# First norm, its transposes and its planes taken by token tile, and the first weight split moved to another engine

## The chip, the cores and the metric

The kernel runs on one core of one Trainium2 chip. The metric is the device time of one execution in microseconds; lower is better. Three executions of the kernel before took 936.32, 938.23 and 940.99 us, with a median of 938.23 us.

## What is computed

One inference step of a decoder layer for 512 prompt tokens and 64 sample tokens (8 sequences of 8 tokens), 576 tokens of 1024 channels in all. The part that the change touches is the beginning:

```python
def rmsnorm(x, g):
    x32 = x.astype(jnp.float32)
    y = x32 * lax.rsqrt(jnp.mean(x32 * x32, -1, keepdims=True) + EPS) * g.astype(jnp.float32)
    return y.astype(x.dtype)

z = rmsnorm(x, g_mix_pre)
pieces = jnp.split(z @ w_in, cuts, axis=-1)   # q, six k/v rows, gates, GLU input, merge gates
```

Behind it come native sparse attention over the prompt and over a paged cache (16 pages of 128 rows, with a learned compression "phi" of blocks of keys and values), a convolution module with 31 taps on the GLU output, the merge of both, an output projection, a second norm and a gated MLP. Everything is computed in float32.

## The kernel before

**Layout.** The 576 tokens are five token tiles: four of 128 rows and one of 64 (`ROWS`). The projection wants channels on partitions, so the normed tokens are transposed on PE. A product in float32 is made of three matmuls with operands split into a high plane (rounded to the matmul's format) and a low plane (the rest): for the tokens these are `zh` and `zl`, for a weight tile `wh` and `wl`. Both planes of a weight tile come from `raw`: ACT copies it to `wh` (`hi`, L829) and DVE subtracts (`lo`, L1252).

**Slots.** The program is a row of weight slots `s`, two buffers deep. In slots 0 to 35 PE does `tile(...)` (L1691 to L1693): 2 halves of 288 tokens, 8 chunks of channels each, 3 matmuls each, 48 in all. A slot waits for `lo_done`, that is for its weight's low plane. The weight DMAs are issued by SP (L571 to L583 at the beginning): five token tiles first, then weight tile 0, weight tile 1, and every later one when the buffer's last split is done.

**The beginning.** ACT first issues nine small parameter loads (L815 to L822), then squares and sums each token tile as it lands (L836) and takes the root (L841); DVE makes mean, epsilon and reciprocal (L1263, L1266) and multiplies the tile by it (L1270). When all five tiles are normed, PE turns them chunk by chunk (L1726): for each of the 8 channel chunks five transposes into one of four pairs of PSUM banks. The gain of the norm is a column of `par`, which PE has transposed from the parameter rows (L1713 to L1716); ACT multiplies by it while it makes `zh` (L851), DVE while it makes `zl` (L1279). A PSUM pair is used again when its low plane is made, and PE starts slot 0 when all 8 chunks are done and the convolution's history (`scv`, L1736) is turned.

**The pages.** After each of slots 0 to 7 PE turns two cache pages, `past(2s)` and `past(2s+1)` (L1748). POOL loads them: `load_page(n)` is a value load of the page number and four DMAs (L674 to L677), with three page buffers, so page n waits until page n - 3 is turned. POOL's list in order: page numbers, `ident` (ready with L665), pages 0 to 2, the attention masks (memsets L653 and selects L658, up to L712), the phi loads for keys (L718) and four bias loads (L724), pages 3 to 15, and from there work that waits for slots 8 and later.

Of the kernel before, what the change touches and what calls it, by code (L numbers as in the profile page):

```python
# [18 lines left out]
F32 = mybir.dt.float32  # L19
# [7 lines left out]
P = 128  # L27
# [173 lines left out]
def build_layer(nc, x_prompt, x_sample, cache_kv, state_kv_win, state_conv, state_ffn, page_table,  # L201
# [6 lines left out]
    with ctx:  # L208
# [20 lines left out]
        sq_x = at("sq_x", [P, TT, D], F32, A)  # L229
# [56 lines left out]
        gffn = at("gffn", [P, D], F32, J - 512)  # L286
        assert FV + TT * D + 3 * 1024 <= I and J - 512 + D <= K - TT * D and C + 2 * FF <= E
# [39 lines left out]
        bphi = small("bphi", [P, 3])  # L327
# [30 lines left out]

        def sem(name):
            return ctx.enter_context(nc.semaphore(name))  # L360
# [19 lines left out]
        rs_step = sem("rs_step")  # L380
# [188 lines left out]
        def _(sp):  # L569
            for i in range(4):  # L570
                sp.dma_start(x[:, i, :], x_prompt[0, i * P:(i + 1) * P, :]).then_inc(x_in[i], 16)  # L571
            sp.dma_start(x[0:NS, 4, :], xs_v).then_inc(x_in[4], 16)
# [12 lines left out]
            for c in range(CT):  # L585
                col_tile(S_GLU + 2 * c, w_in_v, OFF_GLU + CH + c * P)
                col_tile(S_GLU + 2 * c + 1, w_in_v, OFF_GLU + c * P)
# [58 lines left out]
        def _(pool):  # L646
# [31 lines left out]

            load_page(0)
# [40 lines left out]

            load_phi(w_phi_k, 0)
# [3 lines left out]
            for n in range(3, NPG):  # L725
                load_page(n)
# [84 lines left out]
        def _(act):  # L811
            for counted in (u_ev[0], u_ev[1]):
                act.sem_inc(counted, AHEAD)
            v = ffn_conv_w[0].rearrange("w (t p) -> (w t) p", p=P)
            act.dma_start(par_raw[:, 0, :], v[0:P, :]).then_inc(par_in, 16)  # L815
            act.dma_start(par_raw[0:P_CW - P, 1, :], v[P:P_CW, :]).then_inc(par_in, 16)
            act.dma_start(par_raw[P_CW - P:P_FB - P, 1, :], conv_w[0].rearrange("w (t p) -> (w t) p", p=P))\
                .then_inc(par_in, 16)
            for vec, col in ((ffn_conv_b, P_FB), (conv_b, P_CB), (g_mix_pre, P_GPRE), (g_ffn_pre, P_GFFN),
                             (conv_ln_g, P_LNG), (conv_ln_b, P_LNB)):  # L820
                rows = vec[0].rearrange("(t p) -> t p", p=P)
                act.dma_start(par_raw[col - 2 * P:col - 2 * P + rows.shape[0], 2, :], rows).then_inc(par_in, 16)  # L822
# [9 lines left out]
            for t in range(TT + 1):  # L832
                if t < TT:
                    m = ROWS[t]
                    act.wait_ge(x_in[t], 16)
                    nc.scalar.activation(sq_x[0:m, t, :], x[0:m, t, :], ACT.Square,  # L836
                                         accum_out=ss[0:m, t:t + 1]).then_inc(sq_done, 1)
                if t >= 1:
                    m = ROWS[t - 1]
                    act.wait_ge(rs_step, 2 * t)  # L840
                    nc.scalar.activation(rstd[0:m, t - 1:t], ss[0:m, t - 1:t], ACT.Sqrt).then_inc(rs_ok, 1)  # L841
            for hf in range(2):
                act.dma_start(scv[0:4 * HIST, hf, :], state_conv[0, 4 * hf:4 * hf + 4].rearrange("b t c -> (b t) c"))\
                    .then_inc(scv_in, 16)
            hi(0)
            hi(1)
            act.wait_ge(par_ok, 2)
            act.wait_ge(sq_done, TT)
            for k in range(KT):
                act.wait_ge(z_full, k + 1)  # L850
                nc.scalar.activation(zh[:, k, :], pf[:, 1024 * (k % 4):1024 * (k % 4) + NT], ACT.Copy,  # L851
                                     scale=par[:, P_GPRE + k:P_GPRE + k + 1]).then_inc(zhi_ok, 1)
# [395 lines left out]
        def _(dve):  # L1248
# [6 lines left out]
            for counted in (m_ok, cv_step, h_ok):  # L1255
                dve.sem_inc(counted, AHEAD)
            nc.vector.memset(ext[:, :, 0:HIST], 0.0).then_inc(ext0, 1)

            for t in range(TT + 1):
                if t < TT:  # L1260
                    m = ROWS[t]
                    dve.wait_ge(sq_done, t + 1)
                    nc.vector.tensor_scalar(ss[0:m, t:t + 1], ss[0:m, t:t + 1], 1.0 / D, EPS, ALU.mult, ALU.add)\  # L1263
                        .then_inc(rs_step, 1)
                    dve.wait_ge(rs_step, 2 * t + 1)
                    nc.vector.reciprocal(ss[0:m, t:t + 1], ss[0:m, t:t + 1]).then_inc(rs_step, 1)  # L1266
                if t >= 1:
                    i, m = t - 1, ROWS[t - 1]
                    dve.wait_ge(rs_ok, i + 1)
                    nc.vector.tensor_scalar(x[0:m, i, :], x[0:m, i, :], rstd[0:m, i:i + 1], None,  # L1270
                                            ALU.mult).then_inc(xn_ok, 1)
# [4 lines left out]
            lo(0)  # L1276
            for k in range(KT):
                dve.wait_ge(zhi_ok, k + 1)
                nc.vector.scalar_tensor_tensor(zl[:, k, :], pf[:, 1024 * (k % 4):1024 * (k % 4) + NT],  # L1279
# [407 lines left out]
        def _(pe):  # L1687
# [29 lines left out]
            def turn_x(src, full, taken):  # L1717

                for k in range(KT):
                    if k == 3:  # L1720
                        pe.wait_ge(par_ok, 2)
                    if k >= 4:
                        pe.wait_ge(taken, k - 3)
# [531 lines left out]
```

## Time and profile before

| | |
|---|---|
| three runs | 936.32, 938.23, 940.99 us |
| profiled execution | 940.48 us |
| its span, first to last instruction | 938.7 us |
| PE busy | 908.2 us, 97% |
| DVE, ACT, POOL busy | 570.8, 408.3, 223.8 us |
| HBM traffic | 78.71 MB read, 7.18 MB written |

The engines are PE (TensorE matmul; PEld is its weight load), DVE (VectorE), ACT (ScalarE), POOL (GpSimd) and SP (SyncE); a q behind the name is the engine's queue, which issues DMAs. A line such as L1691 is a line of the kernel file before. Times inside the trace are microseconds from the start of the span; "landing" is the time from the issue of a DMA to its last byte.

### The profile page before, as it was taken

Reading aid. Unit: us, or ns where it says so; the run is one execution under the profiler, and the core shown is the slowest. Engines: PE = TensorE matmul, PEld = TensorE weight load, DVE = VectorE, ACT = ScalarE, POOL = GpSimd, SP = SyncE. Lnnn points to the kernel's source line nnn. Section 1 sums busy time; section 2 is a strip of 40 time slices with the busy share of each in tenths; the row PEclk is TensorE's granted clock in tenths of the full one; section 3 lists DMA queues with packets and bytes.
Section 4 is the critical chain, followed back from the end, with each engine's and each line's share of the span. In section 5 each row is a group of like instructions: output and inputs, shape, how many; then the busy total and the mean of one; then the engine's idle time right before and its main releaser. Section 6 shows DMA issues by size and latency. Waiting matters only on the chain.

```text
span 938.7 us, 17652 instructions
## 1 busy us (share of the span) xinstructions
PE 908.2 (97%) x6657; PEld 836.2 (89%) x6657; DVE 570.8 (61%) x1072; ACT 408.3 (43%) x775; POOL 223.8 (24%) x285
## 2 busy tenths in 40 slices
PE   3999999999999999999999999999999999999996
PEld 2899999999788878889889999999999999888885
DVE  4356689898566774467476767666667666123225
ACT  5333254545454544632354555445555444223112
POOL 6454234554433533132100110111110111000000
PEclk9999999999999999999999999999999999999999
DMA  9556543432200000262421332232332222222222
GB/s 246 124 170 214 141 91 72 117 86 69 55 25 1 25 24 29 63 191 86 148 53 45 90 89 81 76 89 69 87 89 79 77 89 83 97 85 89 85 73 102
DMA packets 111618, 84.59 MB, mean 90 GB/s; under 512 B 13570, under 2 KB 98442, under 8 KB 111496
## 3 DMA queue, kind: packets, MB, share of 16 engines
q1 hardware_dynamic: 104512, 65.64, 24.6%
q0 software_dynamic: 4624, 15.19, 5.8%
q10 hardware_dynamic: 2426, 2.98, 1.1%
q8 instruction: 38, 0.62, 0.3%
q14 instruction: 18, 0.15, 0.0%
HBM read 78.71 MB, written 7.18 MB: 92 GB/s over the span
## 4 chain that ended last, share of the span: by engine, by line
PE 88%; DVE 7%; DMA 2%; ACT 2%; issue 1%; SPq 0%; DVEq 0%; ACTq 0%
PE ps L1691 24%; PE ps L1693 23%; PE ps L1692 23%; DVE yc L1309 4%; PE ps L1987 2%; PE ps L1964 2%; DMA raw<-in_w_in_dram 2%; PE ps L1924 2%; DVE wl L1252 2%; PE ps L2098 1%; PE ps L2100 1%; PE ps L1762 1%; PE ps L1927 1%; PE ps L1748 1%; PE ps L1930 1%
## 5 line engine op out<-in xcount | busy, mean ns | idle before, releaser
L1691 PE MATMUL ps<-z,wh 128*128 128x288 f32 x704 | 208.6, 296 | 0.5 <-DVE z L1572 0.5
L1692 PE MATMUL ps<-z,wh 128*128 128x288 f32 x704 | 207.7, 295 | 0.0
L1693 PE MATMUL ps<-z,wl 128*128 128x288 f32 x704 | 207.0, 294 | 0.0
L1252 DVE TENSOR_TENSOR wl<-raw,wh 128x1024 fp32r<-128x1024 f32 (+1 forms) x67 | 88.0, 1314 | 157.0 <-ACT wh L829 156.9
L1691 PE MATMUL ps<-zh,wh 128*128 128x288 f32 (+1 forms) x560 | 174.8, 312 | 3.4 <-ACT g L1016 2.2
L829 ACT CAST wh<-raw 128x1024 fp32r<-128x1024 f32 (+1 forms) x67 | 69.6, 1040 | 236.6 <-PE ps L1693 126.7
L1692 PE MATMUL ps<-zl,wh 128*128 128x288 f32 (+1 forms) x560 | 166.1, 297 | 0.0
L1693 PE MATMUL ps<-zh,wl 128*128 128x288 f32 (+1 forms) x560 | 166.1, 297 | 0.0
L1693 PEld LDWEIGHTS ps<-z,wl 128*128 128x128 f32 x704 | 132.5, 188 | 0.0
L1691 PEld LDWEIGHTS ps<-z,wh 128*128 128x128 f32 x704 | 131.9, 187 | 0.6 <-issue 0.6
L1692 PEld LDWEIGHTS ps<-z,wh 128*128 128x128 f32 x704 | 132.1, 188 | 0.0
L1309 DVE SCALAR_TENSOR_TENSOR yc<-ext,par,yc 128x512 f32<-128x512 f32 (+1 forms) x180 | 114.9, 705 | 0.0
L1691 PEld LDWEIGHTS ps<-zh,wh 128*128 128x128 f32 (+1 forms) x560 | 105.1, 188 | 6.4 <-ACT g L1016 2.5
L1692 PEld LDWEIGHTS ps<-zl,wh 128*128 128x128 f32 (+1 forms) x560 | 105.2, 188 | 0.5
L1693 PEld LDWEIGHTS ps<-zh,wl 128*128 128x128 f32 (+1 forms) x560 | 104.9, 187 | 0.5
L1204 ACT CAST wh<-raw 128x1024 fp32r<-128x1024 f32 x44 | 46.2, 1051 | 132.2 <-PE ps L1693 132.2
L790 POOL TENSOR_TENSOR hs<-cv 128x512 f32<-128x512 f32 x22 | 28.3, 1284 | 292.3 <-DVE cv L1644 292.3
L1644 DVE SCALAR_TENSOR_TENSOR cv<-u,par,cv 128x592 f32<-128x592 f32 x88 | 73.4, 834 | 12.8 <-DVE cv L1640 0.2
L1621 DVE TENSOR_TENSOR wl<-raw,wh 128x1024 fp32r<-128x1024 f32 x44 | 53.8, 1222 | 32.3 <-ACT wh L1204 32.3
L1027 ACT ACTIVATE probs<-ps,nmax 128x512 f32<-128x512 f32 (+5 forms) x76 | 39.0, 516 | 78.2 <-PE ps L1964 58.1
L741 POOL TENSOR_TENSOR yc<-yc,cprod 128x576 f32<-128x576 f32 x30 | 54.9, 1829 | 64.3 <-ACT cprod L922 62.1
L1691 PE MATMUL ps<-wh,hp 128*128 128x512 f32 x176 | 69.1, 392 | 0.0
(305 smaller groups left out, 1626.2 us busy)
## 6 DMA issues: line engine op xcount, KB each, us to landing
raw<-in_w_up_dram SPq DMA_DIRECT2D x44, 512.0 KB, 3.8
raw<-in_w_in_dram SPq DMA_DIRECT2D x30, 512.0 KB, 4.2
raw<-in_w_down_dram SPq DMA_DIRECT2D x22, 512.0 KB, 3.6
raw<-in_w_out_dram SPq DMA_DIRECT2D x8, 512.0 KB, 3.5
page<-in_cache_kv_dram POOLq DMA_DIRECT2D x16, 192.0 KB, 2.9
x<-in_x_prompt_dram SPq DMA_DIRECT2D x4, 512.0 KB, 5.6
raw<-in_w_in_dram SPq DMA_DIRECT2D x8, 256.0 KB, 3.4
raw<-in_w_attn_out_dram SPq DMA_DIRECT2D x16, 128.0 KB, 3.0
```

The lines of the kernel that those rows point to most:

```text
L741: nc.gpsimd.tensor_tensor(yc[:, CT - 1, :], yc[:, CT - 1, :], cprod[:, l % 3, :], ALU.add)\
L790: nc.gpsimd.tensor_tensor(hs[:, 0:SEQ], cv[:, 0, 0:SEQ], cv[:, 1, 0:SEQ], ALU.mult)\
L829: nc.scalar.copy(wh[:, s % 2, 0:n], raw[:, s % 2, 0:n]).then_inc(hi_done, 1)
L1027: nc.scalar.activation(probs_at[n % 4][:, 0:width(n)], ps[:, n % 3, 0:width(n)], ACT.Exp, bias=nmax[:, n:n + 1], accum_out=esum[:, n:n + 1 ...
L1204: nc.scalar.copy(wh[:, b, :], raw[:, b, :]).then_inc(hi_done, 1)
L1252: nc.vector.tensor_tensor(wl[:, s % 2, 0:n], raw[:, s % 2, 0:n], wh[:, s % 2, 0:n].bitcast(F32), ALU.subtract).then_inc(lo_done, 1)
L1309: nc.vector.scalar_tensor_tensor(dst, src, w, dst, ALU.mult, ALU.add)\
L1621: nc.vector.tensor_tensor(wl[:, b, :], raw[:, b, :], wh[:, b, :].bitcast(F32), ALU.subtract)\
L1644: nc.vector.scalar_tensor_tensor(cv[:, j, :], u[:, j, l:l + CEXT], par[:, bass.ds(t + P_FW + l * 2 * FT, 1)], cv[:, j, :], ALU.mult, ALU.a ...
L1691: nc.tensor.matmul(out, ah, bh, start=start, stop=False)
L1692: nc.tensor.matmul(out, ah, bl, start=False, stop=False)
L1693: return nc.tensor.matmul(out, al, bh, start=False, stop=stop)
```

## The change

- The gain of the first norm is loaded as `gpre`, the same 1024 values on all 128 partitions, and DVE multiplies a token tile by the root and by the gain in one instruction. ACT's root takes mean and epsilon as scale and bias (`bphi` column 3), with one early dummy root. `zh` and `zl` are then a plain copy and a plain subtraction, made per token tile.
- SP issues: token tile 0, `gpre`, tiles 1 and 2, weight tile 0, tiles 3 and 4, weight tile 1, the nine parameter loads and the two history loads (both from ACT's queue before), then the other weight tiles.
- PE turns 8 chunks of one token tile at a time. It first does 40 transposes of `ident` onto itself into a bank that slot 0 overwrites, and 4, 3 and 20 more behind tiles 0, 1 and 2. Slot 0's first half (tokens 0 to 287) starts with three tiles; tiles 3 and 4 are turned after its fourth chunk, and parameters and history ahead of its second half.
- Weight tile 0 is split on POOL, ahead of pages 0 to 2.
- On POOL, pages 3 to 5 are loaded behind the masks and ahead of phi, and pages 6 to 15 behind phi and the biases.

```diff
@@ sync
+            x_tile(0)
+            sp.dma_start(gpre[:, :], g_mix_pre[0].partition_broadcast(P)).then_inc(gpre_in, 16)
+            x_tile(1)
+            x_tile(2)
...
+            col_tile(S_GLU, w_in_v, OFF_GLU + CH)
+            x_tile(3)
+            x_tile(4)
+            col_tile(S_GLU + 1, w_in_v, OFF_GLU)
...
@@ gpsimd
+            pool.wait_ge(raw_in[0], raw_value(0))
+            pool.wait_ge(pool_init, init[0])
+            nc.gpsimd.tensor_copy(wh[:, 0, 0:1024], raw[:, 0, 0:1024]).then_inc(hi_done, 1)
+            pool.wait_ge(hi_done, 1)
+            nc.gpsimd.tensor_tensor(wl[:, 0, 0:1024], raw[:, 0, 0:1024], wh[:, 0, 0:1024].bitcast(F32),
+                                    ALU.subtract).then_inc(lo_done, 1)
             load_page(0)
             load_page(1)
             load_page(2)
...
+            for n in range(3, 6):
+                load_page(n)
             load_phi(w_phi_k, 0)
...
-            for n in range(3, NPG):
+            for n in range(6, NPG):
                 load_page(n)
@@ scalar
+            act.wait_ge(eps_ok, 1)
+            nc.scalar.activation(bphi[:, 4:5], bphi[:, 3:4], ACT.Sqrt)
+            square_x(0)
+            square_x(1)
+            square_x(2)
+            z_high(0)
+            z_high(1)
+            z_high(2)
+            square_x(3)
+            square_x(4)
+            act.wait_ge(hi_done, 1)
             hi(1)
+            z_high(3)
+            z_high(4)
@@ vector
+            for t in range(3):
+                recip_x(t)
+                norm_x(t)
+            z_low(0)
+            z_low(1)
+            z_low(2)
+            dve.wait_ge(lo_done, 1)
+            for t in (3, 4):
+                recip_x(t)
+                norm_x(t)
+            z_low(3)
+            z_low(4)
+            lo(1)
@@ tensor
+            def warm(n):
+
+                for _ in range(n):
+                    nc.tensor.transpose(ps[:, 0, 0:P], ident[:, :], ident[:, :])
...
+            warm(40)
+            for i in range(3):
+                pe.wait_ge(xn_ok, i + 1)
+                turn_x(i)
+                warm(4 if i == 0 else 3 if i == 1 else 20)
...
+                elif s == 0:
+
+                    pe.wait_ge(z_ok, 3)
+                    for k in range(KT):
+                        if k == KT // 2:
+                            turn_late()
+                        w = (whk[:, 0, k, :], wlk[:, 0, k, :])
+                        three(pair(0, 0, HALF), w, (zh[:, k, 0:HALF], zl[:, k, 0:HALF]), k == 0, k == KT - 1)
+                    turn_state()
+                    tile(0, 0, 0, KT, z, halves=(1,)).then_inc(slot_used, 1)
```

`turn_late` waits for the norm of tiles 3 and 4 and for low planes 1 and 2 (their PSUM pairs are used again). `turn_state` waits for low plane 3, turns the parameters (they go to `par_ok`), waits for the history and for all five low planes, and turns the history.

## Rows read from the trace of the kernel before

**Rows 1.** The page, its part on the chain that ended last, by engine.
```profile
PE 88%; DVE 7%; DMA 2%; ACT 2%; issue 1%; SPq 0%; DVEq 0%; ACTq 0%
```
**Rows 2.** Busy time by stretch: PE, PEld, DVE, ACT, POOL, granted clock, DMA share, GB/s.
```profile
20.00:30.00 10.00, 6.99 (x28) 4.92 (x28) 7.47 (x10) 5.66 (x9) 8.64 (x22) 1.00 0.48 106
```
**Rows 3.** The chain in order of time, up to 31 us: start, length, what.
```profile
4.19 14.90 DMA raw<-in_w_in_dram
...
21.71 5.45 PE ps L1726 x20
```
**Rows 4.** PE's wait totals (us, times, longest); then PE's timeline (start, us, instruction).
```profile
PEld ps L1726 <- issue: 2.7, 8, 0.3
...
30.35 0.59 PE L1691 MATMUL ps<-zh,wh 128*128 128x288 f32 x1
...
35.02 0.29 PE L1692 MATMUL ps<-zl,wh 128*128 128x288 f32 x1
...
46.88 0.38 PE L1691 MATMUL ps<-zh,wh 128*128 128x288 f32 x1
...
61.34 0.38 PE L1691 MATMUL ps<-zh,wh 128*128 128x288 f32 x1
```
**Rows 5.** PE's timeline at a later idle time, and the stretch behind it.
```profile
239.00 0.40 PE L1691 MATMUL ps<-zh,wh 128*128 128x288 f32 x1 [1.80 <-ACT g L1016]
...
239.70:243.20 3.50, 3.50 (x18) 3.48 (x17) 0.35 (x2) 1.28 (x5) 1.76 (x2) 0.51 0.52 143
```
**Rows 6.** Landing times of x tile 0, x tile 2 and weight tile 0.
```profile
DMA to landing us min/median/max: 4.1/4.1/4.1
...
DMA to landing us min/median/max: 6.1/6.1/6.1
...
DMA to landing us min/median/max: 11.0/11.0/11.0
```
**Rows 7.** ACT and DVE groups: busy us, mean ns; L1565 with min/median/max ns.
```profile
L836 ACT ACTIVATE sq_x<-x 128x1024 f32<-128x1024 f32 x4 | 4.2, 1044 | 0.0
L851 ACT ACTIVATE zh<-ps,par 128x576 fp32r<-128x576 f32 x8 | 5.6, 741 | 2.3 <-PE ps L1726 2.3
...
L1565 DVE SCALAR_TENSOR_TENSOR hb<-x,rstd,gffn x5: 1269/1284/1286, 482.2 to 505.8; 128x1024 f32<-128x1024 f32 x4, 64x1024 f32<-64x1024 f32 x1
...
L1279 DVE SCALAR_TENSOR_TENSOR zl<-ps,par,zh 128x576 fp32r<-128x576 f32 x8 | 6.3, 815 | 5.6 <-ACT zh L851 5.5
```
**Rows 8.** Busy time by stretch, the DMA rate in its last column.
```profile
12.00:13.00 1.00, 0.00 (x0) 0.00 (x0) 0.86 (x3) 1.00 (x3) 1.00 (x3) 1.00 1.23 291
```
**Rows 9.** POOL groups by line and form.
```profile
L750 POOL TENSOR_SCALAR probs<-probs,rinv,gtok 128x512 f32<-128x512 f32 x16 | 13.2, 823 | 22.5 <-DVE rinv L1393 22.4
...
L790 POOL TENSOR_TENSOR hs<-cv 128x512 f32<-128x512 f32 x22 | 28.3, 1284 | 292.3 <-DVE cv L1644 292.3
...
L741 POOL TENSOR_TENSOR yc<-yc,cprod 128x576 f32<-128x576 f32 x30 | 54.9, 1829 | 64.3 <-ACT cprod L922 62.1
```
**Rows 10.** POOL's timeline: page 0, masks, phi, last bias load, page 5.
```profile
8.21 0.59 POOL L674 DMA_DIRECT2D page<-in_cache_kv_dram  x1 [4.93 <-issue]
...
16.05 0.22 POOL L653 MEMSET causal<- 128x128 bf16 x1
...
25.44 3.35 POOL L718 DMA_DIRECT2D phi<-in_w_phi_k_dram  x4
...
30.32 0.56 POOL L724 DMA_DIRECT2D bphi<-in_b_phi_v_dram  x1
...
47.91 0.54 POOL L674 DMA_DIRECT2D page<-in_cache_kv_dram  x1 [2.44 <-PE ps L1748]
```
**Rows 11.** Landing times of pages 0 to 2, pages 3 to 15, the biases.
```profile
DMA to landing us min/median/max: 5.4/6.2/6.6
...
DMA to landing us min/median/max: 2.3/2.7/3.9
...
DMA to landing us min/median/max: 5.4/5.6/6.0
```

More of the change, by code:

```diff
@@ L326, in build_layer @@
         par = small("par", [P, P_ALL])
-        bphi = small("bphi", [P, 3])
+        bphi = small("bphi", [P, 5])
         ss = small("ss", [P, TT])
@@ L829, in hi, with square_x, z_high @@
                 nc.scalar.copy(wh[:, s % 2, 0:n], raw[:, s % 2, 0:n]).then_inc(hi_done, 1)
[L832 to L845, printed above, removed]
+            def square_x(t):
+                m = ROWS[t]
+                act.wait_ge(x_in[t], 16)
+                nc.scalar.activation(sq_x[0:m, t, :], x[0:m, t, :], ACT.Square,
+                                     accum_out=ss[0:m, t:t + 1]).then_inc(sq_done, 1)
+                act.wait_ge(sq_done, t + 1)
+                nc.scalar.activation(rstd[0:m, t:t + 1], ss[0:m, t:t + 1], ACT.Sqrt, scale=1.0 / D,
+                                     bias=bphi[0:m, 3:4]).then_inc(root_ok, 1)
+            def z_high(i):
+                act.wait_ge(z_full, i + 1)
+                nc.scalar.copy(zh[:, :, i * P:i * P + ROWS[i]], turned(i)).then_inc(zhi_ok, 1)
+            act.wait_ge(eps_ok, 1)
[9 more added lines that the diff above has]
+            act.wait_ge(hi_done, 1)
             hi(1)
+            z_high(3)
+            z_high(4)
             act.wait_ge(par_ok, 2)
[L848 to L852, printed above, removed]
             def cmp_bias(j):
@@ new lines, in turn_x, with turn_late @@
+            def turn_x(i):
+                m = ROWS[i]
+                out = turned(i)
+                for k in range(KT):
+                    mm = nc.tensor.transpose(out[:, k, :], x[0:m, i, k * P:(k + 1) * P], ident[0:m, 0:m])
+                mm.then_inc(z_full, 1)
+            pe.wait_ge(const_ok, 1)
+            warm(40)
[3 more added lines that the diff above has]
+                warm(4 if i == 0 else 3 if i == 1 else 20)
+            def turn_late():
+                pe.wait_ge(xn_ok, 4)
+                pe.wait_ge(z_ok, 1)
+                turn_x(3)
+                pe.wait_ge(xn_ok, 5)
+                pe.wait_ge(z_ok, 2)
+                turn_x(4)
@@ new lines, in turn_state @@
+            def turn_state():
+                pe.wait_ge(z_ok, 3)
+                pe.wait_ge(par_in, 16 * 9)
+                nc.tensor.transpose(ps[:, 6, 0:P], par_raw[:, 0, :], ident[:, :])
+                nc.tensor.transpose(ps[:, 6, P:2 * P], par_raw[:, 1, :], ident[:, :])
+                m = P_ALL - 2 * P
+                nc.tensor.transpose(ps[:, 6, 2 * P:P_ALL], par_raw[0:m, 2, :], ident[0:m, 0:m]).then_inc(par_t, 1)
+                pe.wait_ge(scv_in, 32)
+                pe.wait_ge(z_ok, TT)
+                for hf in range(2):
+                    for c in range(CT):
+                        mm = nc.tensor.transpose(ps[:, 4 + hf, c * 120:(c + 1) * 120],
+                                                 scv[0:120, hf, c * P:(c + 1) * P], ident[0:120, 0:120])
+                    mm.then_inc(scv_t, 1)
```

104 lines of the change are left out of this document (44 added, 60 removed).

## The prediction

> **What bounds the kernel now.** I read the page first: PE is 88% of the chain that ended last [rows 1]. So a change to the first stage can only give back time in which PE does not yet multiply, and the gain ends where PE is held by something that did not move with it. Next the table of busy time by stretch [rows 2]: even from 20 to 30 us PE is busy for only 6.99 us and the DMA rate is at 106 GB/s, so neither is used up. The chain in order of time [rows 3] says what fills that start: the second weight tile, issued at 4.19, lands only at 19.1 us, and the first high plane sits behind its split on ACT. Then come two rounds of 20 transposes, the second one 5.45 us from 21.71, and the last planes. PE's timeline gives my marks [rows 4]: slot 0 (the first projection) starts at 30.35, slot 2 at 46.88, slot 4 at 61.34; so a slot is 7.23 us and slot 1 begins at 39.65. The matmuls of slot 0 start 0.24 us apart and go to 0.13 us at 35.0. The same 0.24 us stands in the one later stretch whose granted clock is 0.51 (the 1.2 GHz level), behind an idle time of 1.8 us [rows 5]. The table prints 1.00 for the start, but the spacing says that it ran at the lower level.
>
> **PE's own new start.** x tile 0 lands at 0.93 + 4.1 = 5.0 and tile 2 at 1.84 + 6.1 = 7.9 [rows 6], so 512 KB take 1.45 us. In the new order (tile 0, the broadcast gain, tile 1, tile 2) I expect 5.0, 6.5, 7.9 and 9.4. A tile's norm is square 1.04 and 0.19, root 0.19, reciprocal 0.16, and the multiply by root and gain at 1.28, the duration of this very form at L1565 [rows 7]; the two small DVE steps per tile that go are worth nothing by themselves, as they lie beside ACT. Tile 2 is normed at about 12.5. ACT takes three high planes; from 0.74 us for 576 columns out of PSUM and 1.05 for 1024 out of SBUF I take 1.15 each. DVE takes three low planes: 0.82 for 576, 1.22 for 1024 out of SBUF, so 1.3 each [rows 7]. The low planes queue behind the third norm: 12.5 + 3 x 1.3 = 16.4. A second round of 20 (16 full, 4 of half size) in 5.45 us [rows 3], less 1.3 of issue gaps (half of the 2.7 in rows 4) and 0.3 until the last one drains, is 0.213 us a transpose over 18; at the full clock it would be half, 0.107. So turning three tiles costs 2.6 us and stays ahead of the planes. Slot 0 begins at 16.5 instead of 30.35. Inside it come 48 matmuls (6.4), 27 transposes that now lie between them (2.6), and waits for the norm of tile 4 and its low plane, which stand on DVE behind three low planes and the POOL split (about 1.3). The end is 26.8, with two pages turned (0.8) slot 1 starts at 27.5, and slot 2 could start at 34.7: 12.2 us ahead of 46.88. The parameter transposes and the history copies cost nothing up to there, since they lie before the second half's end; if DVE is 1 us later with them, slot 1 is 1 us later, and the next paragraph hides it.
>
> **What POOL makes of it.** POOL runs its list in order, and the first weight split now stands ahead of everything else on it. Weight tile 0 lands behind 2 MB; in the stretch from 12 to 13 us, before ACT starts on it, the weight tile moves at 291 GB/s [rows 8], hence 9.4 + 1.9 = 11.3 (bounds: 10.8, one x tile's time; 14.6, where it lands now with more ahead of it [rows 6]). A copy or a subtraction of 1024 columns on POOL is not in the trace. The 512-column tensor-scalar takes 0.82, so the copy is between that and 1.65; I take 1.25. The subtraction is at most twice the 1.28 of the plain 512-column form, 2.6, and by the slowest form (1.83 for 576) 3.3 [rows 9]; I take 2.4, as part of each instruction's time doesn't grow with its length. Together 3.7, with bounds 2.7 and 5.0. The split is done at 15.0. Behind it, from the rows of POOL's timeline [rows 10]: value load 0.5; pages 0 to 2 from 8.21 to 16.05, 7.8 us, or 2.61 a page; masks from 16.05 to 25.44, 9.4 us; value load 0.5. So page 3 is issued at 33.2, its second DMA 0.55 later, and it lands 2.7 us on (2.3 to 3.9 for the thirteen later pages; the first three, issued into the crowd at the start, took 5.4 to 6.6) [rows 11]. That is 36.5. Page 3 is turned at the end of slot 1, which PE reaches at 34.3. **PE waits some 2 us, and slot 2 starts at 36.9 instead of 46.88.**
>
> The second place is page 7, turned at the end of slot 3. Pages 4 and 5 follow 3 at 2.61 us each. Then phi and its biases, 25.44 to 30.88 = 5.4 us of issue [rows 10], now stand between pages 5 and 6, where before they were issued while PE was still in slot 0. Page 7 is issued at 33.2 + 2 x 2.61 + 2.1 (page 5's four DMAs) + 5.4 + 0.5 + 2.6 = 49.0, and lands at 49.0 + 0.55 + 2.7 = 52.3. Its queue also holds the phi loads: the small bias loads behind them took 5.4 to 6.0 us against 2.7 [rows 11], so a lag of 0 to 3, and I take 1.0 as page 7 is issued 5 us later than they. Landed 53.3, turned, **slot 4 starts at 53.7 instead of 61.34: 7.6 us gained.** PE by itself would be there at 36.9 + 14.5 = 51.4, or 53.1 if its wait at page 3 drops the clock as the 1.8 us of idle time did (3.4 us at half rate, 1.7 us lost [rows 5]); that loss is hidden by the wait for page 7. From page 8 on POOL needs 5.3 us of each 7.2 us slot and catches up, and all later work is ordered by slots and moves with them. The profiled execution took 940.48 us (span 938.7 and 1.8 around it) and would become 932.9. The median of the runs shown is 938.23, 2.25 lower, and the forecast is made against it: 938.2 - 7.6 = **930.6**.
>
> **A rule against the change.** The 40 warming transposes and the 27 between tiles help only if transposes raise the clock or hold it. In the trace a round of 20 transposes took 5.45 us at 0.213 us each [rows 3], and the matmuls behind it began at the half rate, 0.24 us apart [rows 4]; but there were gaps in and after that round. The Trainium skill, TensorE: Matmul & The Clock Gate, section "Part 4: PE-mode transpose", says that a transpose does not count as PE work in the way that lets the full clock engage. By that rule the time is that of rival B; the trace neither confirms nor excludes it.
>
> **The rivals.** B, the transposes don't raise the clock. With a start at about 3.3, when `ident` is ready, and 0.213 us each, 40 end at 11.9; three tiles and 27 more warming ones are 51 x 0.213 = 10.9, so slot 0 starts at 22.8. Its first half takes 24 x 0.24 = 5.8, the transposes between 4.9, the second half 19 x 0.24 + 5 x 0.13 = 5.2, the pages 0.8: slot 1 at 39.5, 0.2 us ahead of now. Page 5 then still waits for page 2 (issued at 47.91 now [rows 10]), phi comes behind it, and page 7 lands at 47.8 + 2.1 + 5.4 + 0.5 + 2.6 + 0.55 + 3.7 = 62.7: slot 4 at 63.1, 1.8 us late. Time 940; with a clock that rises in the first half 937. For it: the spacing above. Against it: the new run of 40 has no gaps. C, POOL is not late: page 3 is in by 34.3 and page 7 by 48.8. Then PE's own 12.2 us count, 926.0. Against it: POOL would have to be nearly 5 us shorter, more than its whole split. D, slower: B, and page 7 takes 6.4 us to land behind phi, as the first pages did in the crowd, instead of 3.7 (2.7 more), and the wait drops the clock (1.7): 1.8 + 2.7 + 1.7 = 6.2, so 944.4. It decides from the point where slot 1 ends later than 46 us, so that phi's issue is no longer hidden. That the change doesn't do what it says (slot 0 still waits for all five tiles) would put slot 0 near 23 and land between A and B.
>
> **How the numbers follow.** A, the forecast, has 0.60; B 0.25; C 0.08; D 0.07. A's bounds: weight tile 0.5 early to 3.3 late, split 1.0 early to 1.3 late, lag 1 early to 2 late, never all at once, so 928 to 935; a clock dip of 1.7 behind page 7's wait is in it, and the dip at 240 us can come or go with the shift. The range reaches to C's time and to B's: 926 to 940. The measurement can tell some 0.5%, 4.7 us, from no change: A and C are faster, a little of A's upper end is not, a part of B is; so faster 0.66, same 0.27, slower 0.07.
>
> **What would show it.** Right: first matmul near 16.5 us; matmuls 0.13 us apart from the start; the split on POOL at 11.3 to 15.0; PE idle about 2 us just before L1748's counterpart for page 3 and again for page 7, released by a page's DMA; slot 4 near 54. Wrong: starts 0.24 us apart in slot 0 (B), no wait at either page (C), weight tile 0 landing past 13 (all of POOL's chain slides with it), or a third wait, for page 9 or a weight tile.

## The result and the profile after

The changed kernel takes **934.55 us** (median of 5 runs, 933.7 to 936.52). The kernel before, run beside it, takes 940.38 (5 runs, 936.32 to 941.07). The two medians lie 5.8 us apart; the ratio over all of these runs is 0.9954 with an interval of 0.9934 to 0.9973, which is 4.3 us, and I go by that: it comes again below (0.9961). So the changed kernel is faster by some 4 us. The forecast was 930.6 and a gain of 7.6. The direction is right and so are both waits, the size is not: a little over half of it came. The profiled execution took 935.46 us, with a span of 933.7.

The page of the changed kernel: busy time of each engine, and the chain that ended last by engine.
```profile
PE 911.6 (98%) x6724; PEld 842.1 (90%) x6724; DVE 570.7 (61%) x1064; ACT 406.2 (44%) x771; POOL 227.0 (24%) x287
...
PE 84%; DVE 7%; POOL 3%; issue 2%; ACT 1%; DMA 1%; POOLq 0%; DVEq 0%; ACTq 0%
```
Against [rows 1], POOL is new on the chain (3%) and PE has 84 instead of 88%. PE's waits say where the chain leaves PE:
```profile
PE ps L1812 <- DMA page<-in_state_kv_win_dram: 4.3, 2, 2.6
PE ps L1762 <- POOL identb L697: 3.3, 1, 3.3
```
L1812 turns the pages, L1762 is the warming transpose. PE's timeline (start, us, instruction, idle time before it and its releaser) has all my marks; it answers to [rows 4]:
```profile
3.34 6.22 PE L1762 MATMUL ps<-ident 128*128 128x128 f32 x40 [3.34 <-POOL identb L697]
...
15.98 0.37 PE L1739 MATMUL ps<-zh,wh 128*128 128x288 f32 x1 [0.27 <-DVE zl L1313]
16.19 0.29 PE L1740 MATMUL ps<-zl,wh 128*128 128x288 f32 x1
16.32 0.29 PE L1741 MATMUL ps<-zh,wl 128*128 128x288 f32 x1
...
36.20 0.66 PE L1812 MATMUL ps<-ident,page 128*128 128x128 f32 x4 [2.59 <-DMA page<-in_state_kv_win_dram]
36.62 0.38 PE L1739 MATMUL ps<-zh,wh 128*128 128x288 f32 x1
37.09 0.29 PE L1739 MATMUL ps<-zh,wh 128*128 128x288 f32 x1
37.50 0.44 PE L1739 MATMUL ps<-zh,wh 128*128 128x288 f32 x1
...
54.18 0.66 PE L1812 MATMUL ps<-ident,page 128*128 128x128 f32 x4 [1.75 <-DMA page<-in_state_kv_win_dram]
54.60 0.38 PE L1739 MATMUL ps<-zh,wh 128*128 128x288 f32 x1
...
82.73 1.04 PE L1812 MATMUL ps<-ident,page 128*128 128x128 f32 x8
```
Slot 0 starts at 15.98, slot 2 at 36.62, slot 4 at 54.60. The last line is the turning of pages at the end of slot 7. I call its start **M7**, and use it from here on: in all but two of the kernels below, no page is waited for behind it. The same line of the profiled execution before is
```profile
89.47 1.04 PE L1748 MATMUL ps<-ident,page 128*128 128x128 f32 x8
```
So this trace gains 6.7 us up to there, in slot 4 and in slot 7 alike. Whole against whole the two traced executions lie 5.0 us apart (940.48 and 935.46): 1.7 us of the 6.7 are lost again further on.

POOL's timeline, which answers to [rows 10]:
```profile
11.16 2.11 POOL L713 CAST wh<-raw 128x1024 fp32r<-128x1024 f32 x1 [7.88 <-issue]
13.36 2.39 POOL L715 TENSOR_TENSOR wl<-raw,wh 128x1024 fp32r<-128x1024 f32 x1
15.68 0.60 POOL L706 DMA_DIRECT2D page<-in_cache_kv_dram  x1
...
33.26 0.60 POOL L706 DMA_DIRECT2D page<-in_cache_kv_dram  x1 [0.97 <-issue]
...
40.67 3.33 POOL L756 DMA_DIRECT2D phi<-in_w_phi_k_dram  x4
...
48.80 0.54 POOL L707 DMA_DIRECT2D page<-in_state_kv_win_dram  x1
```
and what that last DMA, the second one of page 7, took to land (before: 2.7 in the median, [rows 11]):
```profile
DMA to landing us min/median/max: 5.3/5.3/5.3
```
Busy time by stretch (PE, PEld, DVE, ACT, POOL, granted clock, DMA share, GB/s):
```profile
3.00:5.00 2.00, 1.66 (x8) 1.66 (x9) 0.00 (x0) 0.68 (x1) 0.29 (x1) 1.00 0.76 285
5.00:7.00 2.00, 2.00 (x13) 2.00 (x12) 0.42 (x2) 0.76 (x3) 0.00 (x0) 1.00 0.91 354
7.00:9.00 2.00, 2.00 (x21) 2.00 (x20) 1.03 (x1) 1.01 (x2) 0.00 (x0) 1.00 1.03 383
37.40:40.80 3.40, 3.40 (x16) 3.40 (x16) 0.00 (x0) 0.21 (x1) 2.87 (x7) 0.51 1.00 304
43.00:48.00 5.00, 5.00 (x42) 5.00 (x41) 2.05 (x4) 2.81 (x8) 5.00 (x10) 1.00 1.03 170
231.90:235.40 3.50, 3.14 (x13) 3.12 (x14) 0.91 (x4) 1.33 (x7) 0.86 (x3) 0.52 0.57 150
505.00:508.50 3.50, 3.50 (x17) 3.50 (x16) 0.33 (x2) 1.28 (x1) 0.00 (x0) 0.51 0.00 0
```
The 40 transposes go from one in 0.21 us (8 in the 1.66 us that PE was busy) to one in 0.10 us (21 in 2 us) in the first three lines: the clock rises on them. Behind the wait for page 3 stands a stretch at the 1.2 GHz level, as forecast. Two more stand at 232 and 505 us; the trace before has a single one, at 239.7 [rows 5]. (I leave out the last 3 us of every trace, where the clock is low and PE has no work left.) And while phi comes in (43 to 48 us) the DMA share is 1.03, with only 170 GB/s moved.

### The profile page after: what moved, and what is told of

It is laid out like the page before. It is cut to its first block, busy times and chain, and to the rows that moved or that the text cites. A ratio compares the mean times of both kernels' runs of the same rounds, so it can differ in the third digit from the quotient of the medians.

```text
span 933.7 us, 17788 instructions
## 1 busy us (share of the span) xinstructions
PE 911.6 (98%) x6724; PEld 842.1 (90%) x6724; DVE 570.7 (61%) x1064; ACT 406.2 (44%) x771; POOL 227.0 (24%) x287
## 4 chain that ended last, share of the span: by engine, by line
PE 84%; DVE 7%; POOL 3%; issue 2%; ACT 1%; DMA 1%; POOLq 0%; DVEq 0%; ACTq 0%
PE ps L1739 23%; PE ps L1741 22%; PE ps L1740 22%; DVE yc L1357 4%; PE ps L2061 2%; PE ps L2038 2%; PE ps L1998 2%; DVE wl L1290 2%; PE ps L2172 1%; PE ps L2174 1%; PE ps L1826 1%; PE ps L2001 1%; PE ps L2004 1%; PE ps L2057 1%; DMA page<-in_state_kv_win_dram 1%
## 5 line engine op out<-in xcount | busy, mean ns | idle before, releaser
L1290 DVE TENSOR_TENSOR wl<-raw,wh 128x1024 fp32r<-128x1024 f32 x66 | 86.5, 1312 | 157.1 <-ACT wh L860 157.1
L860 ACT CAST wh<-raw 128x1024 fp32r<-128x1024 f32 x66 | 68.5, 1040 | 230.6 <-PE ps L1741 124.0
L1242 ACT CAST wh<-raw 128x1024 fp32r<-128x1024 f32 x44 | 46.2, 1049 | 133.9 <-PE ps L1741 133.9
L1669 DVE TENSOR_TENSOR wl<-raw,wh 128x1024 fp32r<-128x1024 f32 x44 | 53.8, 1223 | 33.5 <-ACT wh L1242 33.5
```

The lines of the kernel that those rows point to most:

```text
L860: nc.scalar.copy(wh[:, s % 2, 0:n], raw[:, s % 2, 0:n]).then_inc(hi_done, 1)
L1242: nc.scalar.copy(wh[:, b, :], raw[:, b, :]).then_inc(hi_done, 1)
L1290: nc.vector.tensor_tensor(wl[:, s % 2, 0:n], raw[:, s % 2, 0:n], wh[:, s % 2, 0:n].bitcast(F32), ALU.subtract).then_inc(lo_done, 1)
L1669: nc.vector.tensor_tensor(wl[:, b, :], raw[:, b, :], wh[:, b, :].bitcast(F32), ALU.subtract)\
```

## The experiments

Two accounts were to be told apart. By **the pages** (P), PE's start is hidden as soon as it is early enough, and what counts is when pages 3, 6 and 7 land: POOL's list, and phi's transfers, set it. By **PE**, the start itself and the clock set it. A third question was why the gain was 4 and not 7.6.

### The two kernels once more

`after_again` is the changed kernel and `b_again` and `b_look1` are the kernel before, all without an edit.

> The changed kernel once more, beside the others of this set on one chip, so that five executions become ten. P: slot 4 starts at 54.6 +- 0.5 in its profile, since POOL's list and not the start of slot 0 sets it, and the median is 5 us under that of the kernel before. C: a lower gain, under 3 us.

Measured: 935.26 against 939.32, ratio 0.9961 (0.9942 to 0.9979), M7 82.97; it waits 3.11 us for page 3 and 1.42 for page 7. The result stands.

> The kernel before, unchanged, run for the granted clock of each of its executions. The profiled execution of the changed kernel has three stretches of 3.4 us at half rate inside the span (37, 232, 505 us), the one before it one (240 us) behind its cold start. Theory P (POOL's list holds the gain, the half-rate stretches are chance and strike both kernels alike): the mean clock varies from run to run between about 0.992 and 0.998 here too, and the time follows it, some 1.7 us for each 0.002. Rival C (the changed kernel pays for its gain with more half-rate stretches): the clock here stays at 0.996 to 0.998 in every run.

> The kernel before, one more profiled execution for its start. In the one that the forecast was made from, slot 4 starts at 61.34; in b_again at 59.1, with its 20 transposes and the clock's rise earlier. S: the execution that the forecast was made from was at the late end, and this one starts slot 4 between 59.0 and 60.5. T: at 61.3 again.

Measured: `b_again` 939.50 against 939.52, ratio 0.9992 (0.9973 to 1.001), its profiled execution 936.62; `b_look1` 936.37. Their traces of the same program differ from the one that I forecast from. First `b_again`'s PE timeline, then M7 of `b_again` and of `b_look1`:
```profile
29.46 0.59 PE L1691 MATMUL ps<-zh,wh 128*128 128x288 f32 x1
...
30.81 0.40 PE L1693 MATMUL ps<-zh,wl 128*128 128x288 f32 x1
31.05 0.30 PE L1691 MATMUL ps<-zh,wh 128*128 128x288 f32 x1
...
87.22 1.03 PE L1748 MATMUL ps<-ident,page 128*128 128x128 f32 x8
```
```profile
87.07 1.03 PE L1748 MATMUL ps<-ident,page 128*128 128x128 f32 x8
```
Slot 0 starts 0.9 us earlier than in [rows 4], and its matmuls leave the half rate at 31.05 instead of 35.0. That makes M7 2.25 us earlier (2.4 in `b_look1`). Neither trace has a half-rate stretch later on.

From M7 to the end, the three traces of the kernel before take 851.0 (940.48 - 89.47), 849.4 and 849.3 us, with one, no and no half-rate stretch; those of the changed kernel 852.7 with two and 851.3 with one. So the rest of the program takes **849.3 us, and some 1.7 more for each half-rate stretch** of 3.4 us. The traces of the kernels below fit this to 0.5 us (6.8 us at half rate counted twice), but for the two that wait behind M7 (`free_last` and `phi_last`).

What brings these later stretches about is not the wait by itself. Ahead of the one at 239.7 us PE had been idle for 1.80 us [rows 5], and the same idle time stands in `b_again` with the full clock behind it:
```profile
236.74 0.40 PE L1691 MATMUL ps<-zh,wh 128*128 128x288 f32 x1 [1.80 <-ACT g L1016]
...
236.80:240.20 3.40, 3.40 (x30) 3.25 (x30) 1.00 (x5) 1.28 (x5) 1.78 (x3) 1.00 0.66 182
```
The two traces of the changed kernel differ in the same way: behind 1.81 us of idle time at 232 us the first one falls to half rate, and that of `after_again` doesn't. What an execution with a late start and none of them would take is then 89.5 + 849.3 = 938.8. In all, 134 executions of the kernel before (`b_again`, and those run beside the experiments) have a granted clock beside their time:

| mean granted clock | executions | median us |
|---|---|---|
| 0.999 | 40 | 936.45 |
| 0.997 | 17 | 939.11 |
| 0.995 and 0.996 | 20 | 939.65 |
| 0.994 | 57 | 940.23 |

Of the 40 with the clock at 0.999, 35 are under 937.4, so they have the early start. My trace has 0.997 and 940.48, 1.4 above the median of that row and above every execution in it (940.13 at most). The 57 at 0.994 lie 0.005 below the first row, which is worth 0.005 x 936 = 4.7 us of clock, yet they are only 3.8 us slower: that leaves no room for a late start of 2.25. The execution of 936.32 us in the first set can't have had one either. So by these times the late start is the rare one, and I had taken my marks from it. Only three starts were traced; how often the late one comes is inferred, not seen.

### The parts of the change

`order_only`: the kernel before, with nothing but the new order of POOL's loads.
```
+            for n in range(3, 6):
+                load_page(n)
             load_phi(w_phi_k, 0)
...
-            for n in range(3, NPG):
+            for n in range(6, NPG):
```


> The kernel before, with pages 3 to 5 loaded ahead of phi and the biases: the last part of the change alone. P: phi's 5.4 us of issue, which lay beside slot 0, now stand between pages 5 and 6 while PE turns pages; page 7 lands near 62.8 where slot 3 ends at 60.9, so PE waits some 2 us and the time is 1 to 3.5 us above the kernel before. C: no difference.

Measured: 944.95 against 939.32, ratio 1.0073 (1.0049 to 1.0097). The order alone costs 5.6 us, more than the 1 to 3.5 expected. Its PE timeline, the stretch behind it, and the weight tile issued at 53.8 us:
```profile
60.11 0.66 PE L1750 MATMUL ps<-ident,page 128*128 128x128 f32 x4 [1.86 <-DMA page<-in_state_kv_win_dram]
62.36 1.11 PE L1750 MATMUL ps<-ident,page 128*128 128x128 f32 x4 [1.60 <-DMA page<-in_state_kv_win_dram]
...
61.40:68.20 6.80, 5.84 (x25) 5.84 (x26) 3.43 (x8) 0.82 (x4) 4.23 (x8) 0.50 0.84 238
...
raw<-in_w_in_dram SPq DMA_DIRECT2D x1, 512.0 KB, 10.8
```
Two waits, 3.5 us, and a half-rate stretch that is twice as long as those above (6.8 us, so 3.4 lost) move M7 to 93.56, 6.3 to 6.5 behind the early traces. The tile takes 10.8 us to land instead of some 4.

`order_fill2`: the same, with transposes of `ident` to bridge both waits (17 before page 6, 15 before page 7). PE's wait for `past_ev` moves up ahead of them.
```
             def past(n):
+                if n >= 4:
+                    pe.wait_ge(past_ev, 3 * (n - 3))
+                for _ in range({6: 17, 7: 15}.get(n, 0)):
+                    nc.tensor.transpose(ps[:, 4 + n % 4, 0:P], ident[:, :], ident[:, :])
                 pe.wait_ge(page_in[n % 3], 32 * (n // 3 + 1))
```


> As order_only, and PE fills its waits for pages 6 and 7 with 17 and 15 transposes of ident into the bank that it is about to write. In order_only 6.8 us at half rate follow these waits (61.4 us). Q (the wait itself costs 3.5 us, and the half rate behind it 3.4 more): no half-rate stretch behind 60 us, and 3 us less than order_only, near 942. R (the clock falls for another reason): stretch and time stay, 945.

Measured: 943.15 against 939.86, ratio 1.0044 (1.0026 to 1.0062), M7 91.85, and no half-rate stretch in the trace. Of the 5.6 us some 2.3 were the clock; the other 3.3 are the pages.

`phi_first` undoes the order in the changed kernel: phi and its biases ahead of pages 3 to 5.
```
-            for n in range(3, 6):
-                load_page(n)
             load_phi(w_phi_k, 0)
...
+            for n in range(3, 6):
+                load_page(n)
             for n in range(6, NPG):
```


> The changed kernel with phi and the biases ahead of page 3 again, as in the kernel before: the reordering of POOL's list undone, the rest kept. S: page 3 is issued 5.4 us later and behind phi, at 38.7, and lands at 43 to 45, so PE waits 9 to 11 us there once, half rate follows for 3.4 or 6.8 us, and no later page is waited for: slot 2 at 43.5 to 45, slot 4 at 60 to 63; 940 to 943. T: the order of these two is worth nothing, 935.

Measured: 944.31 against 939.37, ratio 1.0052 (1.0031 to 1.0073), 9 us above the changed kernel. PE's timeline and the stretch:
```profile
44.03 1.11 PE L1812 MATMUL ps<-ident,page 128*128 128x128 f32 x4 [10.42 <-DMA page<-in_state_kv_win_dram]
...
37.70:47.90 10.20, 3.87 (x17) 3.88 (x18) 0.00 (x0) 0.71 (x3) 7.89 (x15) 0.50 0.86 200
```
So the two parts of the change need each other. The new first stage without the new order is slower than the kernel before, and so is the new order without the new first stage.

`no_warm`: the changed kernel without its warming transposes.
```
-            warm(40)
             for i in range(3):
                 pe.wait_ge(xn_ok, i + 1)
                 turn_x(i)
-                warm(4 if i == 0 else 3 if i == 1 else 20)
```


> The changed kernel without its 67 extra transposes. P: slot 0 runs at half rate for its first stretch (starts 0.24 us apart) and slot 1 starts 2 to 5 us later than in the changed kernel, between 29 and 32 us; but page 3 lands at 36.2 as before, so slot 2 starts within 0.6 us of where it did, slot 4 too, and the time is that of the changed kernel within 1 us. C, by which PE's own start counts: 2 to 4 us more than the changed kernel.

Measured: 939.05 against 939.32, ratio 1.0002 (0.9983 to 1.0022). The whole gain is gone, which is a miss for P: the start was to be hidden. PE's timeline, the stretch behind page 6, and the weight tile issued at 46.5:
```profile
17.48 0.44 PE L1740 MATMUL ps<-zl,wh 128*128 128x288 f32 x1
17.72 0.44 PE L1741 MATMUL ps<-zh,wl 128*128 128x288 f32 x1
...
55.14 1.12 PE L1810 MATMUL ps<-ident,page 128*128 128x128 f32 x4 [3.87 <-DMA page<-in_state_kv_win_dram]
...
53.20:60.00 6.80, 4.28 (x18) 3.89 (x19) 4.65 (x11) 1.42 (x6) 2.24 (x5) 0.50 0.87 246
...
DMA to landing us min/median/max: 10.1/10.1/10.1
```
Slot 0 runs at 0.24 us a matmul until 22.5, and slot 1 ends so late that page 3 is in. But the delay doesn't stay hidden. The weight tiles are issued as PE frees their buffers. Here one goes out at 46.5, in front of page 6 and into phi's transfers; the second DMA of page 6 takes 7.6 us (4.9 in the changed kernel, where the tile goes out behind it, at 47.3), and PE waits 3.87 us for it and then runs 6.8 us at half rate. M7 is 86.83, 3.9 behind the changed kernel's.

`split_back` puts the first weight split back to ACT and DVE.
```
-            nc.gpsimd.tensor_copy(wh[:, 0, 0:1024], raw[:, 0, 0:1024]).then_inc(hi_done, 1)
...
             z_high(1)
+            hi(0)
...
             z_low(1)
+            lo(0)
             z_low(2)
-            dve.wait_ge(lo_done, 1)
```


> The changed kernel with weight tile 0 split by ACT (behind the second high plane) and DVE (behind the second low plane) again, and nothing ahead of the pages on POOL. P: slot 0 starts about 1.2 us later (17.2), but masks are done at 25.5 instead of 32.3, page 3 is issued at 27.5 and never waited for, slot 2 starts near 35.1 instead of 36.6; the wait for page 7 stays (2 to 3 us), slot 4 starts near 52.2: 2.4 us less than the changed kernel. C: 1 us more than the changed kernel, for the later slot 0.

Measured: 934.55 against 939.32, ratio 0.9957 (0.994 to 0.9974), the same as the changed kernel. Slot 0 starts at 17.05 and page 3 is no longer waited for; the wait has gone to page 6 (1.68) and page 7 (1.45), with 6.8 us at half rate, and M7 is 84.31. The 2.4 us expected from it didn't come. POOL's 4.5 us for the split bring nothing, and taking them away brings nothing.

`fill_wait` bridges the changed kernel's wait for page 3 with 24 transposes of `ident`.
```
             def past(n):
+                for _ in range({3: 24}.get(n, 0)):
+                    nc.tensor.transpose(ps[:, 4 + n % 4, 0:P], ident[:, :], ident[:, :])
```


> The changed kernel with 24 transposes of ident ahead of PE's wait for page 3. The half-rate stretch at 37 us goes, slot 2 and slot 3 end 1.7 us earlier, and PE waits 3.4 us for page 7 instead of 1.75; its landing near 54.1 is set by POOL's list and phi, so slot 4 starts at 54.6 as before and the time is that of the changed kernel within 1 us, unless the longer wait for page 7 makes the clock fall there: then 2 to 3.4 us more.

Measured: 937.35 against 939.86, ratio 0.9976 (0.9962 to 0.999), so about 2 us slower than the changed kernel. The clock did stay up, and then fell later. Busy time by stretch, and PE's timeline:
```profile
37.40:40.80 3.40, 3.40 (x27) 3.40 (x27) 0.00 (x0) 0.21 (x1) 2.87 (x7) 1.00 0.99 286
54.30:61.10 6.80, 6.14 (x28) 6.00 (x27) 2.73 (x7) 1.42 (x6) 4.22 (x8) 0.50 0.68 189
...
53.77 0.67 PE L1814 MATMUL ps<-ident,page 128*128 128x128 f32 x4 [3.31 <-DMA page<-in_state_kv_win_dram]
```
PE that is faster in slot 2 frees its weight buffer earlier. The tile goes out at 45.7 instead of 47.3, ahead of page 6, whose second DMA takes 6.9 us to land. By these traces the half rate of slot 2 in the changed kernel is hidden *and* keeps that tile out of the way; no run moves the tile alone.

### What is moved off POOL

`phi_sp` sends phi and its biases from SP, behind weight tile 3.
```
                 col_tile(S_GLU + 2 * c + 1, w_in_v, OFF_GLU + c * P)
+                if c == 1:
...
+                            sp.dma_start(phi[g * HD:(g + 1) * HD, 0, :, f * HD:(f + 1) * HD], v[f])\
+                                .then_inc(phi_in[0], 16)
...
-            load_phi(w_phi_k, 0)
```


> The changed kernel, with the phi loads for keys and the four bias loads issued by SP behind weight tile 3 instead of by POOL between pages 5 and 6. P: PE's wait for page 3 stays (2.6 us, slot 2 at 36.6), the wait for page 7 (1.75 us) is gone, slot 4 starts at 51.1, or at 52.8 where the wait for page 3 drops the clock; 1.8 to 3.5 us less than the changed kernel, 931 to 933 us. C: no change beyond 1 us.

Measured: 934.98 against 939.52, ratio 0.9946 (0.9923 to 0.9968), M7 81.65. The wait for page 7 is gone, but the wait for page 3 has grown to 3.72 us: with phi ahead of it on SP's queue, a weight tile goes out at 31.9 us instead of 28.6, and page 3 beside it takes 3.4 us to land. M7 is 1.1 us earlier, and the expected 931 to 933 us were not reached.

`masks_mid` moves the masks behind pages 3 to 5 (`load_page(3)` to `load_page(5)` stand ahead of the block with `causal`).

> The changed kernel, with all masks moved behind pages 3 to 5, just ahead of phi. P: page 3 is issued as soon as page 0 is turned (26.5), so its wait is gone and slot 2 starts near 34; but pages 6 and 7 now stand behind masks and phi (15 us of issue) and page 7 lands near 59.5, so PE waits there 8 to 11 us and slot 4 starts near 60, 5.4 us later than in the changed kernel: 939 to 941 us. C, by which the page waits cost little and are given back later: within 1.5 us of the changed kernel.

Measured: 944.99 against 939.52, ratio 1.005 (1.003 to 1.0069). Page 3 is no longer waited for, and masks and phi together keep page 6 back, by more than the 8 to 11 us expected:
```profile
62.16 2.00 PE L1812 MATMUL ps<-ident,page 128*128 128x128 f32 x8 [14.00 <-DMA page<-in_state_kv_win_dram]
```
`free_pool` does both, with the masks in pieces: `causal` and `rowsel` ahead of page 3, `newmask` behind page 4, `cmpmask` behind page 6, the rest behind page 8. `free_pool2` is the same kernel again.

> The changed kernel with phi and its biases on SP, and the masks in pieces between the pages: two ahead of page 3, newmask behind page 4, cmpmask behind page 6, the rest behind page 8. P: neither page wait is left, slot 2 starts at 34.0 and slot 4 at 48.4, 6.2 us ahead of the changed kernel: 928 to 929 us, PE's own limit. C: 1 to 2 us less than the changed kernel at most.

> free_pool once more, on the chip of free_early, as its first set had six executions. U: the pages behind slot 7 at 78.3 +- 0.5 in its profile, 929 to 931, no more than 2 us above free_early.

Measured: 929.19 against 939.52, ratio 0.9873 (0.9848 to 0.9899), and 928.18 against 940.15, ratio 0.9879 (0.9863 to 0.9896). PE's timeline of `free_pool2`, and its table by stretch:
```profile
34.56 0.66 PE L1821 MATMUL ps<-ident,page 128*128 128x128 f32 x4 [0.96 <-DMA page<-in_state_kv_win_dram]
...
77.55 1.03 PE L1821 MATMUL ps<-ident,page 128*128 128x128 f32 x8
...
30.00:90.00 60.00, 59.04 (x456) 58.80 (x455) 35.61 (x69) 19.43 (x55) 32.75 (x69) 1.00 0.71 204
```
Both sets came out where they were expected. This is the fastest version of all: in this trace one wait of 0.96 us, no half rate before 90 us, and M7 5.2 us ahead of the changed kernel's.

The next kernels ask where phi is best sent from SP. `free_late` is `free_pool2` with phi behind weight tile 7 (`if c == 3`), `free_last` with phi behind tile 9 (`if j == 1` in the loop over `S_KV`), `free_early` with phi ahead of weight tile 2. `phi_last` is `phi_sp` with phi behind tile 9, and `split_late` is `split_back` with phi on SP behind tile 7.

> As free_pool, but SP issues phi and the biases behind weight tile 7 (near 60 us) instead of weight tile 3. In free_pool page 3 was still waited for by 1.5 us, and phi was moving at that time. Q (what is left are transfers that crowd the pages): no page is waited for, slot 2 starts at 34.0, slot 4 at 48.5, and the time is 1.5 to 2.5 us under free_pool, near 927. R (page 3 is late by POOL's list alone, whatever else moves): the wait of 1.5 us stays and the time is that of free_pool, 929.

> The changed kernel with weight tile 0 split by ACT and DVE again and phi on SP behind weight tile 7; masks stay ahead of page 3. Q: no page wait; slot 0 starts at 17.1 and slot 4 at 50.1, 1.5 us behind free_late: 928 to 929. So the split on POOL would be worth that much and no more, and only where POOL is free.

> As free_late, with phi and the biases issued by SP behind weight tile 9, when the last pages are on their way and phi is wanted only after slot 9. S (phi's megabyte slows whichever pages are asked for beside it, on any queue: page 3 in free_pool, page 9 in free_late): no page is waited for, the pages behind slot 7 are turned at 76.4, 6 us ahead of the changed kernel, and the time is 927 to 928. T (something else holds PE by then): a new wait of 2 us or more, 930 and above.

> The changed kernel, with only phi and the biases moved to SP behind weight tile 9, masks and split as in the change. S: PE waits for page 3 as before (2.6 us, slot 2 at 36.6, half rate behind it) and for no other page, so slot 4 starts at 52.8 instead of 54.6 and the time is 2 us under the changed kernel, near 933. T: no difference.

> As free_pool (masks in pieces between the pages), with phi and the biases issued by SP right behind the history loads, ahead of weight tile 2, near 15 us. Then phi moves beside pages 0 to 2, which have 4 us and more to spare, as it moved beside slot 0 in the kernel before. U (each later page has only some 3 us to spare, so phi's megabyte costs a wait wherever it meets one, and nothing here): no page is waited for or 1.6 us at most for page 9, as in free_last; the pages behind slot 7 are turned at 76.4 to 78.2, and the time is 927 to 930. V (weight tile 2 or the pages 0 to 2 become late): a wait before slot 2 and 932 or more.

| kernel | us / before beside it | ratio (95%) | M7 | waits of PE for a page, us |
|---|---|---|---|---|
| free_late | 935.10 / 939.86 | 0.9960 (0.9943 to 0.9977) | 83.93 | page 9: 4.78 |
| split_late | 932.25 / 939.86 | 0.9923 (0.9896 to 0.995) | 79.61 | page 11: 1.79 |
| free_last | 934.77 / 939.37 | 0.9964 (0.9944 to 0.9984) | 78.45 | page 9: 1.55, page 15: 1.69 |
| phi_last | 935.46 / 939.37 | 0.9971 (0.9956 to 0.9985) | 79.02 | page 3: 2.54, page 15: 0.68 |
| free_early | 930.46 / 940.15 | 0.9891 (0.9876 to 0.9906) | 81.06 | page 3: 0.38 |

Only `free_early` came out within 1 us of what was expected; the others are 2.5 to 8 us above it. M7 stands ahead of page 15, so the last waits of `free_last` and `phi_last` come on top of it.

Phi goes out at 50.5 us in `free_late`, at 51.8 in `split_late`, at 67.1 in `free_last`. On whichever queue, a page that is issued behind it is late: page 7 in the changed kernel, 9 or 11 here, 15 behind tile 9. There PE also waits where it first multiplies with phi: the table of PE's waits of `free_last` has
```profile
PE ps L1835 <- issue: 1.5, 1, 1.5
```
and `phi_last` has 2.1 us there. At 23.2 us (`free_pool2`) phi costs least, but not nothing: page 3, issued at 28.2, takes 6.3 us to land and is waited for by 0.96 us (1.47 in `free_pool`), while in `free_late`, where nothing of phi moves yet, no wait is left there.

Two of the waits have another cause. In `free_early` PE waits 2.4 us for ACT ahead of slot 2 (37.02 us). ACT's timeline has
```profile
33.86 1.04 ACT L868 CAST wh<-raw 128x1024 fp32r<-128x1024 f32 x1 [13.59 <-DMA raw<-in_w_in_dram]
```
This is weight tile 2: behind phi and the biases on SP's queue it goes out at 27.4 us instead of 22.8, takes 6.3 us to land and is split 7.8 us later than in `free_pool2`. That is the wait of account V in the expectation, though the time stays under its 932 us. In `free_last` page 9 lands in a normal 2.4 us, but POOL issues its second DMA at 54.8 instead of 52.1, because its mask instructions took longer (the four selects of `cmpmask` 2.92 us instead of 1.84). `free_late` has this too, with phi on top (5.5 us to land). What lengthens them isn't known.

## Why the prediction was wrong in size

By its own steps:

- **PE's new start.** Right. Slot 0 at 15.98 (forecast 16.5), full rate from its first matmuls, 0.13 us apart; its end at 25.8 (26.8).
- **The rule against the change, and rival B.** They fell. The transposes raise the clock: 13 of them in the stretch from 5 to 7 us, 21 in the next. Without them (`no_warm`) slot 0 begins at 0.24 us a matmul, and the gain is gone. The rule of the Trainium skill, TensorE: Matmul & The Clock Gate, section "Part 4: PE-mode transpose", is not borne out for these 128x128 transposes; the measurement decides.
- **POOL's list.** Right in its sum, and that by luck. The copy was above its upper bound (2.11 us against 1.65), the subtraction 2.39 against 2.4, the split over at 15.7 instead of 15.0. Pages 0 to 2 then took 6.6 us instead of 7.8, with no value load (0.5) ahead of them, and the masks (10.0) and the next value load (1.0) took 1.1 us more than forecast. The errors cancel: page 3 was issued at 33.26 (33.2). PE waited 2.59 us for it (some 2), slot 2 began at 36.62 (36.9), and the half rate behind it was hidden by the wait for page 7, as forecast. Rival C fell with that: both waits are there. That such losses are hidden isn't a rule, though. In `no_warm` and `fill_wait` a different pace of PE in slots 0 to 2 cost 2 to 4 us in the end.
- **Page 7's lag behind phi.** The first term that was mis-sized. I added 1.0 us to a landing of 2.7; it was 2.6 (5.3). The second DMA of the page went out at 48.80 instead of 49.55, and PE began slot 4 at 54.60 instead of 53.7: **0.9 us**. The bounds had it in (0 to 3). What I did not see is that the lag seems to depend on where the weight tile falls: page 6 lands in 7.6 and 6.9 us where a tile goes out ahead of it (`no_warm`, `fill_wait`), in 4.9 where it goes out behind.
- **The mark 61.34.** The step that failed: "PE's timeline gives my marks [rows 4]". They were those of one execution with a late start. Their M7 lies 2.25 and 2.4 us behind that of the other two traces of the same program, and by the table of 134 executions it is the rare case. In those other two slot 4 starts near 59.1, which is 4.5 us from the changed kernel's 54.60, not 6.7. 7.6 - 0.9 - 2.3 = **4.4 us**; M7 gives 4.1 to 4.5 between the early traces (87.22, 87.07) and the changed kernel's (82.73, 82.97); the two comparisons of whole times gave 4.3 and 3.7. I had looked at the difference between the traced time and the median (2.25 us), and put it to the level alone, not to the gain.
- **The level.** 938.23 was the median of 3 runs; over 134 executions it is 939.8. That puts the forecast time itself 1.5 us too low.
- **Half-rate stretches further on.** The changed kernel's two traces have one and two behind M7, those of before one, none and none. Each costs some 1.7 us. The mean granted clock is 0.9961 over the 134 executions before and 0.9933 over the 12 of `after_again`; the 0.0028 between them are 2.6 us, and 1.7 of these are the stretch behind page 3, which is hidden. So some 0.9 us goes to half rate later on, that I had not in the sum. It would make 3.5 us of the 4.4; the two comparisons can't tell these apart. Against the traced execution alone, which the sum was built on (forecast 932.9, measured 935.46), the miss is page 7's 0.9 and the 1.7 of one more stretch.

For P speak `order_only`, `phi_first` and `free_pool`: the order of POOL's list moves the time by 5 to 9 us, and the first stage only pays with it. Against P in its pure form speak `no_warm` and `fill_wait`: PE's pace in slots 0 to 2 isn't hidden. The traces say that it decides when weight tiles go out, and so how late page 6 is; this last link is read from them and not tested by itself.

## What to carry to other kernels

When an engine's in-order list feeds the bottleneck, write down the deadline of each entry, and put a load with small rows where no deadline is near; here the same load cost a wait of 1 to 1.5 us early and up to 4.8 us in the middle. Take the marks of a forecast from more than one profiled execution: compare the traced time with the lowest and the median ones first, and ask in which stage they part. A wait that isn't hidden can cost more than its length, where the half rate follows it; but bridging it also moves every transfer that PE's pace releases. And when the errors of a sum cancel, check its terms one by one, as here in POOL's list.

## What the runs showed of the hardware

- The load of phi, 1 MB in rows of 64 float32 values (256 B), keeps the DMA engines at a share of 1.01 to 1.03 with 163 to 170 GB/s, where x came in at 354 to 383. What is issued beside it lands late whatever its queue: a page in 4.9 to 7.6 us instead of 2.7, a weight tile in up to 10.8 instead of some 4. The Trainium skill, DMA: Bandwidth & Descriptors, section "Specifications", asks for at least 512 B a transfer for the full rate. The low rate agrees with that. The packets show it only where SP issues phi: in `free_pool2` 2783 of 3781 between 24 and 30 us are under 512 B, in the changed kernel, where POOL issues it, 55 of 262 between 43 and 48 us.
- Half rate can follow an idle time, and need not. The wait of 2.59 us for page 3 in the changed kernel has it behind it, that of 2.54 us in `phi_last` has not:
```profile
36.02 0.66 PE L1817 MATMUL ps<-ident,page 128*128 128x128 f32 x4 [2.54 <-DMA page<-in_state_kv_win_dram]
...
36.80:38.50 1.70, 1.70 (x16) 1.70 (x15) 0.00 (x0) 0.62 (x3) 1.16 (x4) 1.00 0.93 214
```
  Where it came, it lasted 3.4 us behind 1.8 to 3.7 us of idle time (pages 3, and [rows 5]), but 6.8 us in `order_only`, `split_back`, `no_warm` and `fill_wait`, where two waits of 3.1 to 4.5 us in sum stand close together, and in `free_late` (one wait, 4.78). It is 10.2 us at the wait of 10.42 in `phi_first`, and 13.7 us at the one of 14.0 in `masks_mid`. I had priced each at 1.7 us.
- POOL takes 2.11 us for a 128x1024 copy into fp32r and 2.39 us for the subtraction; the copy is more than twice the 0.82 us of the 512-column form in [rows 9], of which I had made the bound.
- One program starts in two ways 2.25 us apart, and the granted clock printed for the first stage (1.00) doesn't tell them apart; the spacing of the matmuls does.
